# The small product for beta and the decays: standing weights, moving tokens, behind the first product of the delta rule

## What was changed

The small product is turned round: the small weights stand (128 x 32), 256 tokens move, 16 x 3 = 48 products into `ps[0:32, 4, 0:256]`. It is called `decay_product` and stands on TensorE behind the linear (0, 0) instead of ahead of it. Its result has heads on partitions and tokens along the row, so ScalarE copies it to `ab_rows` (at tick 3 of the first block of (0, 1)) and TensorE turns it with two transposes (`decay_turn`, tick 7 of that block). `decays(0)`, now with the sum and the sigmoid inside it, moves to tick 11 of that block; `decay_step` and `decays(1)` move from behind (0, 0) to behind (0, 1). The small weights get another place in SBUF.

```diff
-    small_w, small_hi, small_lo = at(134, NCH, 32), rat(136, NCH, 32), rat(134, NCH, 32)
+    small_w, small_hi, small_lo = at(171.5, NCH, 32), rat(173.5, NCH, 32), rat(171.5, NCH, 32)
+    ab_rows = at(175.5, T)
...
-        te.wait_ge(small_lo_done, 1)
-        te.wait_ge(peer_copied, 8)
-        for t in range(2):
+        def decay_product():
+
+            te.wait_ge(small_lo_done, 1)
+            te.wait_ge(peer_copied, 8)
             for k in range(NCH):
-                if t == 0:
-                    tile_ready(k)
-                last = passes_moving(ps[:, 4, 32 * t:32 * t + 32], (small_hi[:, k, :], small_lo[:, k, :]),
-                                     [v[:, k, t * P:(t + 1) * P] for v in h_halves], k == 0, k == NCH - 1)
-        last.then_inc(ab_done, 1)
+                last = passes(ps[0:32, 4, 0:T], (small_hi[:, k, :], small_lo[:, k, :]),
+                              [v[:, k, :] for v in h_halves], k == 0, k == NCH - 1)
+            last.then_inc(ab_product, 1)
+
+        def decay_turn():
+            te.wait_ge(ab_copied, 1)
+            for t in range(2):
+                last = te.transpose(ps[:, 4, 32 * t:32 * t + 32], ab_rows[0:32, t * P:(t + 1) * P], ident[0:32, 0:32])
+            last.then_inc(ab_done, 1)
...
         def delta_tick(n, s):
+            if (n, s) == (FIRST["a_in"] + 2, 7):
+                decay_turn()
...
             if (p, part) == (0, 0):
+                decay_product()
+            elif (p, part) == (0, 1):
                 decay_step()
```

On ScalarE:

```diff
-        se.wait_ge(ab_added, 1)
         ab = ps[:, 4, 0:64].rearrange("p (t s h) -> p h t s", t=2, s=2)
-        se.activation(beta_, ab[:, :, :, 1], ACT.Sigmoid).then_inc(beta_done, 1)
 
         def decays(j):
             if j == 0:
+                se.wait_ge(ab_added, 1)
+                se.activation(beta_, ab[:, :, :, 1], ACT.Sigmoid).then_inc(beta_done, 1)
                 se.wait_ge(decay_dve, 1)
...
         def delta_tick(n, s):
-            if (n, s) == (FIRST["a_in"], 7):
+            if (n, s) == (FIRST["a_in"] + 2, 3):
+                se.wait_ge(ab_product, 1)
+                se.activation(ab_rows[0:32], ps[0:32, 4, 0:T], ACT.Copy).then_inc(ab_copied, 1)
+            elif (n, s) == (FIRST["a_in"] + 2, 11):
                 decays(0)
...
-            if (p, part) == (0, 0):
+            if (p, part) == (0, 1):
                 decays(1)
```

More of the change, by code:

```diff
@@ L481, in build @@
     small_hi_done, small_lo_done, ab_done, ab_added = sem("small_hi_done"), sem("small_lo_done"), sem("ab_done"), sem("ab_added")
+    ab_product, ab_copied = sem("ab_product"), sem("ab_copied")
     beta_done, decay_act, decay_dve, decay_sums = sem("beta_done"), sem("decay_act"), sem("decay_dve"), sem("decay_sums")
@@ L998, in tensor_program @@
         for p, part in a_linears:
-            tick = delta_tick if (p, part) not in ((0, 0), (0, 1), (0, 2)) else None
-            pair = linear(n, pair, 2, 16, h_halves, tile_ready if n == FIRST["a_in"] else None, tick=tick)
+            pair = linear(n, pair, 2, 16, h_halves, tile_ready if n == FIRST["a_in"] else None, tick=delta_tick)
             n += 2
             if (p, part) == (0, 0):
+                decay_product()
+            elif (p, part) == (0, 1):
                 decay_step()
@@ L2025, in vector_program @@
             link.wrote(ve.memset(r[:, :, 0:TAPS_A - 1], 0.0))
-        ve.wait_ge(ab_done, 1)
         ab = ps[:, 4, 0:64].rearrange("p (t s h) -> p h t s", t=2, s=2)
-        ve.tensor_tensor(gx_, ab[:, :, :, 0], wide(Pm("dt_bias", 0, NH).unsqueeze(2), [P, NH, 2]),
-                         ALU.add).then_inc(ab_added, 1)
         def decays(j):
             if j == 0:
+                ve.wait_ge(ab_done, 1)
+                ve.tensor_tensor(gx_, ab[:, :, :, 0], wide(Pm("dt_bias", 0, NH).unsqueeze(2), [P, NH, 2]),
+                                 ALU.add).then_inc(ab_added, 1)
                 ve.wait_ge(ab_added, 1)
@@ L2152, in delta_tick @@
         def delta_tick(n, s):
-            if (n, s) == (FIRST["a_in"], 7):
+            if (n, s) == (FIRST["a_in"] + 2, 11):
                 decays(0)
```

## What the kernel has to compute

```python
proj = h @ w_in.astype(h.dtype)
qkv = proj[..., :3 * A_INNER]
z = proj[..., 3 * A_INNER:4 * A_INNER]
a_in = proj[..., 4 * A_INNER:4 * A_INNER + A_HEADS]
b_in = proj[..., 4 * A_INNER + A_HEADS:]
...
beta = jax.nn.sigmoid(b_in.astype(jnp.float32))
g = -jnp.exp(a_log.astype(jnp.float32)) * jax.nn.softplus(
    a_in.astype(jnp.float32) + dt_bias.astype(jnp.float32))
...
gc = jnp.cumsum(g, axis=-1)
```

## Baseline

| what | value |
|---|---|
| median of 3 executions | 3743.5 us (3742.71 to 3745.0) |
| the profiled execution, its own time | 3746.52 us |
| its span, first to last instruction | 3745.2 us |
| mean granted TensorE clock | 0.895 of full |
| TensorE busy | 3100.6 us |
| VectorE, ScalarE, GpSimd busy | 2279.3, 1149.8, 1563.8 us |

### Profiler output for the unedited kernel

How to read it: one execution, slowest core, us unless ns; L and a number is a source line. 1 busy time by engine, 2 the same in 40 slices (tenths; PEclk the granted TensorE clock), 3 DMA queues, 4 the chain that set the end, 5 groups by cost and what they waited for, 6 DMA issues and landing times.

```text
span 3745.2 us, 43879 instructions
## 1 busy us (share of the span) xinstructions
PE 3100.6 (83%) x17636; PEld 2436.3 (65%) x17636; DVE 2279.3 (61%) x3221; ACT 1149.8 (31%) x2183; POOL 1563.8 (42%) x1344
## 2 busy tenths in 40 slices
PE   6656777798877787877788777998888889899999
PEld 6655766798833333333333333898888889899998
DVE  4897777754567767745454443575555544565663
ACT  3323323344311111111000002443333333455553
POOL 1744999322355555555555552132222222221122
PEclk8878888899989989898988888898888889999999
DMA  4322333444599999999999997232222213444443
GB/s 163 135 90 82 110 107 106 156 169 147 209 395 421 421 421 419 420 410 380 421 422 421 421 422 284 102 124 91 90 91 91 91 65 116 158 166 161 158 151 142
DMA packets 118859, 838.03 MB, mean 224 GB/s; under 512 B 12929, under 2 KB 14977, under 8 KB 17921
## 3 DMA queue, kind: packets, MB, share of 16 engines
q0 software_dynamic: 73728, 536.90, 34.7%
q1 hardware_dynamic: 40320, 287.33, 21.6%
q10 hardware_dynamic: 4608, 10.99, 0.8%
HBM read 833.08 MB, written 2.10 MB: 223 GB/s over the span
## 4 chain that ended last, share of the span: by engine, by line
PE 53%; DMA 21%; DVE 11%; POOL 10%; issue 2%; ACT 2%; ACTq 0%; DVEq 0%; POOLq 0%
PE ps L616 53%; DMA float_at<-v_tab,float_at 20%; DVE float_at L1661 6%; POOL float32r_at L2255 2%; POOL float_at L2291 2%; POOL float_at L2294 2%; POOL float_at L2298 1%; POOL float_at L2299 1%; POOL float_at L2330 1%; DVE float32r_at L1637 1%; DVE float_at L2188 1%; POOL float_at L2341 0%; DMA float_at<-x 0%; DVE float_at L2000 0%; PE ps L632 0%
## 5 line engine op out<-in xcount | busy, mean ns | idle before, releaser
L616 PE MATMUL ps<-float32r_at 128*128 128x256 f32 (+1 forms) x12832 | 1718.8, 295 | 219.4 <-DVE float_at L1831 66.9
L616 PEld LDWEIGHTS ps<-float32r_at 128*128 128x128 f32 x12832 | 1646.4, 199 | 263.7 <-issue 206.2
L616 PE MATMUL ps<-float_at 128*128 128x512 f32 (+6 forms) x4596 | 1443.1, 485 | 399.1 <-DMA float_at<-v_tab,float_at 244.8
L616 PEld LDWEIGHTS ps<-float_at 128*128 128x128 f32 (+2 forms) x4596 | 786.2, 215 | 1014.8 <-issue 630.5
L2255 POOL TENSOR_TENSOR float32r_at<-float_at,float32r_at 128x512 fp32r<-128x512 f32 x348 | 484.0, 1401 | 1330.8 <-ACT float32r_at L1155 1330.8
L1637 DVE TENSOR_TENSOR float32r_at<-float_at,float32r_at 128x512 fp32r<-128x512 f32 x740 | 648.5, 919 | 380.5 <-ACT float32r_at L1155 380.3
L2000 DVE CUSTOM_DVE_ANT_0 float_at<-float_at 128x2048 f32<-128x2048 f32 x256 | 583.4, 2292 | 390.7 <-DMA float_at<-u_tab,float_at 384.3
L1155 ACT ACTIVATE float32r_at<-float_at 128x512 fp32r<-128x512 f32 x1088 | 602.1, 620 | 426.4 <-PE ps L616 426.3
L2341 POOL DMA_INDIRECT float_at<-v_tab,float_at x256 | 378.1, 1477 | 484.2 <-PE ps L616 465.7
L2330 POOL DMA_INDIRECT float_at<-u_tab,float_at x256 | 330.8, 1292 | 109.9 <-issue 76.4
L1661 DVE SCALAR_TENSOR_TENSOR float_at<-float_at 128x256 f32<-128x256 f32 (+4 forms) x574 | 330.4, 591 | 31.0 <-POOL float_at L2363 14.0
(11 more groups left out here) (213 smaller groups left out, 1284.2 us busy)
## 6 DMA issues: line engine op xcount, KB each, us to landing
float_at<-weights SPq DMA_DIRECT2D x272, 1024.0 KB, 4.8
float_at<-u_tab,float_at POOLq DMA_INDIRECT x256, 12.4
float_at<-v_tab,float_at POOLq DMA_INDIRECT x256, 12.5
float_at<-x ACTq DMA_DIRECT2D x2, 1024.0 KB, 18.3
float_at<-bcT ACTq DMA_DIRECT2D x8, 256.0 KB, 2.8
float_at<-x ACTq DMA_DIRECT2D x1, 2048.0 KB, 7.6
float_at<-rel_rev ACTq DMA_DIRECT2D x1, 2048.0 KB, 10.2
out<-float_at SPq DMA_DIRECT2D x8, 256.0 KB, 2.5
```

The costliest lines, as they stand in the source:

```text
L616: return te.matmul(out_, lhsT, rhs, start=start, stop=stop, skip_group_check=True)
```

## Measured

The edit hardly moved the run time (-0.23%).

| kernel | median of the runs | ratio to the kernel before, 95% interval |
|---|---|---|
| before | 3742.49 us (3738.3 to 3745.0, 8 runs) | |
| changed | 3734.0 us (3729.98 to 3735.61, 8 runs) | 0.9977 [0.9966, 0.9987] |
| changed, timed once more | 3733.07 us (3729.49 to 3737.13, 9 runs), before 3741.19 us | 0.9977 [0.9967, 0.9986] |

What follows compares the result with a forecast made beforehand. TensorE was taken to bound the chain up to 2397, VectorE and ScalarE also counting after. -20.7 + 4.0 + 5.8 + 0.3 = -10.6, then +0.2 + 0.4 = -10.0 us: 3743.5 to 3733.5; 8-in-10 range 3729 to 3741.

Steps and rivals of the forecast that it cites:

- The product removed and the turned one: On TensorE: the old product ahead of (0, 0) goes, -20.7 us; 48 turned instructions behind (0, 0) come, +5.8 us.
- The start: TensorE starts (0, 0) at 2343.9 instead of 2339.93, after VectorE's three subtractions: +4.0 us, and +0.2 for GpSimd's overlap.
- The 0.2 for GpSimd: GpSimd's quarter of the third block overlaps VectorE's third subtraction ahead of (0, 0): +0.2 us, possible 0 to 1.1.
- The first linear: Linear (0, 0) begins at low clock as before: 13.8 us again, no term, bounds -1.1 to +1.5 us.
- Transposes: Two transposes of the small product's result on TensorE, within (0, 1): +0.3 us.
- The covers: Spare time before TensorE would wait: transposes' copy 2.5 us, decays 2.9, last cast for (0, 2)'s block 2, the thinnest.
- The evacuation of (0, 2): Behind (0, 1), `decays(1)` precedes the casts for (1, 0), so this evacuation starts 0.4 us behind its copy: +0.4, between 0 and 1.6.
- Table loads: ScalarE's loads for the decays: 1.28 us each by the trace, nothing further; the skill's rule of about 2.66 was not followed.

Runs made afterwards that it cites:

- The doubled product: Changed kernel with the small product computed twice in its place, 96 instructions instead of 48: 11.1 us for them, squares at 59.9 us, end at 1401.9.
- The place alone: Changed kernel with the old product (96 instructions, 32 columns moving) behind (0, 0), no copy or transposes: 3744.69 us against 3740.9 before, ratio 1.0006.
- the form alone: Changed kernel with the turned product ahead of (0, 0), copy, transposes and decays left in place: 3730.0 us against 3740.9 before, ratio 0.9968.
- the form with everything early: Changed kernel with the turned product ahead of (0, 0) and copy, transposes, decays and sums one linear earlier: 3728.56 us against 3740.9 before, ratio 0.9962.

## Review

### Why the prediction came out as it did

The forecast was 3733.5 us and the measured median 3734.0. That they lie so close is in part luck: the forecast took 10.0 us off a median of three, 3743.5, where eight executions gave 3742.49, and the timed difference is 8.5 (5 to 13). Closer to what the sum is about are the distances: -10.5 and -11.1 at the squares, -10.1 and -11.5 at the end. Its mechanism is shown by the parts; not each of its terms and statements held.

- *The product removed and the turned one.* -20.7 and +5.8 forecast, 5.6 measured, near the linear's price and at clock 1.00. The doubled product confirms the price. By the rows of before, as an estimate, 48 instructions fewer at 0.215 us are worth 10.3 us of this, and the clock the other 4.7.
- *The start.* +4.0 +0.2 forecast, 3.95 measured. The 0.2 for GpSimd beside the third subtraction did not come: VectorE's three took 3.96 us.
- *The first linear.* 13.8 us forecast, about 13.3 and 13.9 in the two profiles: inside the bounds that I gave, set by when the clock rose.
- *Transposes.* 0.3 forecast, 0.3 measured (two in 0.31 us), without a wait.
- *The covers.* 2.5, 2.9 and 2 us forecast; measured 2.4, 3.1 and 2.7. The thinnest is the copy's, not the last cast's as I had it.
- *The evacuation of (0, 2).* +0.4 forecast; it began 0.46 us behind its copy, before 0.10, TensorE's wait was +0.35, and moving `decays(1)` took 0.26 of it back.
- *Table loads.* 1.28 us each again, L1446, its exp and L1448's load back to back:

```profile
2364.06 1.28 ACT L1446 ACT_TABLE_LOAD   x1
2365.35 0.23 ACT L1446 ACTIVATE float_at<-float_at 128x32 f32<-128x32 f32 x1
2365.60 1.28 ACT L1448 ACT_TABLE_LOAD   x1
```

*What the prediction did not weigh:* it took form and place as one. The experiments part them. The place alone gives nothing (1.0006), the form alone as much as both, and the form with everything early 3.5 us more by the first profile of the changed kernel and 4.9 by the second. The place behind (0, 0) costs the 4 us of start that I had in the sum and returns a cover for ScalarE's copy that I did not see, since I only looked whether the copy was in time, not what made it so.

### What to carry to other kernels

A product with few columns is best turned so that the many columns move: it needed half the instructions here, and in these runs TensorE's clock stayed up through it, where with 32 columns moving it fell or never rose although TensorE was always busy. Before a product is moved, list what it covers at its old and its new place (here 4 us of start, and ScalarE's evacuation and copy), and read so small a gain as a distance from the last unchanged instruction, not from spans.

### What the hardware showed that was not expected

- 96 instructions of 32 moving columns took 20.7 us at 0.50, with TensorE busy for 20.66 us and no rise. Begun at 1.00 they took 16.0 and 16.7 us, as the clock fell 5 us within them while TensorE was busy all the time.
- With 18 products of constants in the standstill the clock stayed at 1.00 over a gap of 1.66 us, and a product of 48 and a linear took 5.6 and 11.8 us at once. Float32 products of 512 columns took 0.86 us each at full clock.
- The clock fell to 0.50 at the end of a wait of 2.9 us in the middle of work, and 1.3 us behind the end of one of 2.5 us; it stayed there for 3.4 us each time.
